# GpSimd adds the squares of an RMS norm by fours, and TensorE sums two tiles in place of eight

## The edit

For the blocks 0 to 3 of the norms 1 to 8, GpSimd adds the squares of the channel tiles 0 to 3, and those of 4 to 7, each with three additions of two operands: the partial sums lie in fp32 in two of the three buffers of `sgt`, and the last addition writes bf16 into the place of tile 0 or 4. TensorE then sums tiles 0 and 4 alone. Norm 0 and every norm's last block stay as they were. The additions stand in GpSimd's program behind the load of the first feed-forward weights (norm 2l+1), behind the load of the third projection of the next layer (norm 2l), and at its end (norm 8).

```diff
--- before.py
+++ after.py
@@ -630,8 +630,27 @@
     def pe_sums(e, N, bi, ring):
         n = BLKS[bi][1]
         b = ring.take(e, "nm_ln", N, bi)
-        e.wait_ge(*on("nm_sq", N, bi))
-        mm(e, b, n, [(onesB, sq[:, bi % 2, d, 0:n]) for d in range(DT)]).then_inc(*ev("nm_ps", N, bi))
+        added = pool_adds(N, bi)
+        e.wait_ge(*on(*(("nm_add", N, bi, 1, 2) if added else ("nm_sq", N, bi))))
+        mm(e, b, n, [(onesB, sq[:, bi % 2, d, 0:n]) for d in ((0, 4) if added else range(DT))]).then_inc(*ev("nm_ps", N, bi))
+
+    def pool_adds(N, bi):
+
+        return N > 0 and bi < NB - 1
+
+    def pool_squares(e, N):
+        for bi in range(NB - 1):
+            n = BLKS[bi][1]
+            e.wait_ge(*on("nm_sq", N, bi))
+            for i in range(3):
+                for half in range(2):
+                    acc, s = sgt[:, half, 0:n], sq[:, bi % 2, 4 * half:4 * half + 4, 0:n]
+                    if i:
+                        e.wait_ge(*on("nm_add", N, bi, half, i - 1))
+                    elif bi:
+                        e.wait_ge(*on("nm_add", N, bi - 1, half, 2))
+                    e.tensor_tensor(out=s[:, 0, :] if i == 2 else acc, in0=acc if i else s[:, 0, :], in1=s[:, i + 1, :],
+                                    op=ALU.add).then_inc(*ev("nm_add", N, bi, half, i))
 
     def act_root(e, N, bi):
         n = BLKS[bi][1]
@@ -1645,6 +1664,12 @@
                 if key == ("ffi", l, f0 + 2):
                     e.wait_ge(*on(*(("fo_ps", l, g - 1, NB - 1, DT - 1) if g else ("wo_ps", l, NB - 1, DT - 1))))
                     e.dma_start(out=wF[:, 0:DT * (f1 - f0) * 128], in_=wffo_d[l][:, f0 * 1024:f1 * 1024]).then_inc(*dv("wF", l, g))
+            if key == ("ffi", l, 0):
+                pool_squares(e, 2 * l + 1)
+            if key == ("proj", l, 5) and l:
+                pool_squares(e, 2 * l)
+            if n == len(order) - 1:
+                pool_squares(e, LAST)
             if key == ("ffi", l, 3):
                 after(e, ("sc_last", l, 1), *all_out("v", l), *all_out("x", l))
                 for dst, nm in ((new_cf, "v"), (new_pl, "x")):
```

## The computation

```python
def rmsnorm(x, g):
    xf = x.astype(f32)
    y = xf * lax.rsqrt(jnp.mean(xf * xf, axis=-1, keepdims=True) + RMS_EPS)
    return (y * g.astype(f32)).astype(x.dtype)

def trunk(x, ...):
    for i in range(DEPTH):                       # 4
        h = rmsnorm(x, norm1_g[i])
        proj = jnp.einsum('nld,de->nle', h, w_in[i])
        ...                                      # four mixers and their gates
        x = x + merged @ w_out[i]
        h2 = rmsnorm(x, norm2_g[i])
        g, up = jnp.split(h2 @ w_ffn_in[i], 2, axis=-1)
        x = x + (jax.nn.silu(g) * up) @ w_ffn_out[i]
    return rmsnorm(x, final_g), ...
```

## The kernel as it stood

| | before |
|---|---|
| median of three runs | 4320.44 us |
| lowest of them | 4309.3 us |
| the profiled execution: its time | 4314.32 us |
| the profiled execution: span of the slowest core | 4312.8 us |
| spans of the eight cores | 4287.9 to 4312.8 us |
| granted TensorE clock, mean of a core | 0.983 to 0.989 |
| TensorE busy (matmuls) | 4089.6 us, 95% |
| VectorE busy | 2177.1 us, 50% |
| ScalarE busy | 1286.4 us, 30% |
| GpSimd busy | 148.0 us, 3% |
| chain of waits that ended last | TensorE 83%, VectorE 7%, issue 3%, ScalarE 3%, DMA 3% |

### One profiled run, no edit

How to read it: one execution, slowest core, us unless ns; L and a number is a source line. 1 busy time by engine, 2 the same in 40 slices (tenths; PEclk the granted TensorE clock), 3 DMA queues, 4 the chain that set the end, 5 groups by cost and what they waited for, 6 DMA issues and landing times.

```text
span 4312.8 us, 66641 instructions; the slowest of 8 cores (4287.9 to 4312.8 us)
## 1 busy us (share of the span) xinstructions
PE 4089.6 (95%) x22448; PEld 2170.2 (50%) x22448; DVE 2177.1 (50%) x4635; ACT 1286.4 (30%) x2248; POOL 148.0 (3%) x281
## 2 busy tenths in 40 slices
PE   5889999999988999999998999999998899999998
PEld 2444555555544555555545455555554445555554
DVE  5576563443565665344356665433435665533224
ACT  4433332011353333210145433311024433320112
POOL 0000000000000000000000000000000000000000
PEclk9999999999999999999999999999999999999999
DMA  6622228214352224221245221512215422181222
GB/s 138 112 57 47 46 37 44 39 28 71 64 106 67 47 35 45 36 42 37 40 85 112 41 49 32 51 25 53 39 28 116 87 47 47 22 58 32 35 37 84
DMA packets 178103, 238.93 MB, mean 55 GB/s; under 512 B 47232, under 2 KB 144640, under 8 KB 175296
## 3 DMA queue, kind: packets, MB, share of 16 engines
q0 software_dynamic: 68816, 149.51, 25.3%
q1 hardware_dynamic: 108960, 85.16, 7.3%
HBM read 340.96 MB, written 44.35 MB: 89 GB/s over the span
## 4 chain that ended last, share of the span: by engine, by line
PE 83%; DVE 7%; issue 3%; ACT 3%; DMA 3%; DVEq 0%; SPq 0%; ACTq 0%; POOLq 0%
PE ps L387 82%; DVE arena L655 1%; DVE arena L755 1%; DMA arena<-scr_x 1%; ACT arena L627 1%; DVE arena L752 1%; DMA arena<-toep 1%; DVE arena L1175 1%; DMA arena<-xin 1%; DVE arena L1256 0%; DVE arena L990 0%; DVE arena L863 0%; ACT arena L1161 0%; PE ps L739 0%; PE ps L458 0%
## 5 line engine op out<-in xcount | busy, mean ns | idle before, releaser
L387 PE MATMUL ps<-arena 128*128 128x436 bf16 (+3 forms) x21808 | 4034.9, 347 | 129.5 <-ACT arena L627 49.9
L387 PEld LDWEIGHTS ps<-arena 128*128 128x128 bf16 x21808 | 2130.7, 98 | 2009.4 <-issue 242.1
L1234 DVE TENSOR_TENSOR arena<-arena,ps 128x436 bf16<-128x436 f32 (+1 forms) x440 | 266.5, 607 | 861.8 <-PE ps L387 853.2
L1225 ACT ACTIVATE arena<-ps 128x436 f32<-128x436 f32 (+1 forms) x440 | 234.3, 534 | 1450.7 <-PE ps L387 1450.5
L1161 ACT ACTIVATE arena<-ps,arena 128x436 f32<-128x436 f32 (+1 forms) x640 | 398.4, 624 | 743.8 <-PE ps L387 735.1
L1175 DVE TENSOR_TENSOR arena<-arena,ps 128x436 f32<-128x436 f32 (+3 forms) x640 | 388.1, 606 | 397.1 <-ACT arena L1161 374.0
L1256 DVE TENSOR_TENSOR arena<-arena,ps 128x436 f32<-128x436 f32 (+1 forms) x480 | 290.4, 606 | 299.5 <-PE ps L387 299.5
L1179 DVE TENSOR_TENSOR arena<-arena 128x436 bf16<-128x436 bf16 (+1 forms) x480 | 293.9, 612 | 85.6 <-DVE arena L1175 85.6
L655 DVE SCALAR_TENSOR_TENSOR arena<-arena 128x436 bf16<-128x436 f32 (+3 forms) x360 | 225.2, 665 | 102.6 <-ACT arena L644 102.2
L627 ACT ACTIVATE arena<-arena 128x436 bf16<-128x436 f32 (+1 forms) x360 | 168.9, 551 | 341.3 <-DVE arena L1204 175.0
L755 DVE SCALAR_TENSOR_TENSOR arena<-arena 128x64 f32<-128x64 f32 (+2 forms) x640 | 162.9, 296 | 33.8 <-DVE arena L752 0.5
(11 more groups left out here) (129 smaller groups left out, 933.4 us busy)
## 6 DMA issues: line engine op xcount, KB each, us to landing
arena<-wffi POOLq DMA_DIRECT2D x88, 512.0 KB, 5.2
arena<-wgate POOLq DMA_DIRECT2D x64, 640.0 KB, 6.9
arena<-wp POOLq DMA_DIRECT2D x28, 512.0 KB, 6.9
arena<-wffo POOLq DMA_DIRECT2D x8, 1792.0 KB, 13.6
arena<-toep POOLq DMA_DIRECT2D x16, 640.0 KB, 8.8
arena<-wout POOLq DMA_DIRECT2D x16, 512.0 KB, 7.1
arena<-wffo POOLq DMA_DIRECT2D x4, 2048.0 KB, 18.3
arena<-xin SPq DMA_DIRECT2D x8, 872.0 KB, 10.1
```

Source lines behind the costliest of these rows:

```text
L387: last = e.matmul(PS[:, b, 0:n], lhsT=lh, rhs=rh, start=(i == 0), stop=(i == len(pairs) - 1))
L1225: e.activation(out=sgt[:, s, 0:n], in_=PS[:, bank["sgf", l, f, bi], 0:n], func=AF.Silu).then_inc(*ev("sgf", l, f, bi))
L1234: e.tensor_tensor(out=ub[:, f - FGROUPS[g][0], c0:c0 + n], in0=sgt[:, slot["ub", l, f, bi], 0:n], in1=PS[:, bank["ub", l, f, bi], 0:n], op ...
```

## Forecast, written ahead of the run

The prediction took TensorE, busy 12.00 of 12 us in the feed-forward norm, as the bound. A gain of 26.6 us less 8 us of waits gave some -18 us: forecast 4303 us, range 4280 to 4335.

## Measured

New time over old: 1.0056, so slower.

| | before | after |
|---|---|---|
| median of seven runs | 4314.33 us | 4338.88 us |
| ratio to before, 95% interval | | 1.0056 [1.0043, 1.0069] |
| the profiled execution, its time | 4314.32 us | 4334.93 us |
| spans of the eight cores | 4287.9 to 4312.8 us | 4321.5 to 4333.3 us |
| TensorE busy, matmuls | 4089.6 us, 22448 | 4067.3 us, 22256 |

The kernel became slower by 0.56%, some 24 us. The ratios leave disturbed executions out, in which the cores of a die ran at a lower clock. TensorE has its 192 matmuls less, and is busy for 22 us less, in a span that is 20 us longer. At 185 ns each these matmuls were priced at 35.5 us. Most of the difference goes with the granted clock: its mean was 1.00 in all four feed-forward norms of the kernel before and 0.93 to 0.97 in those of the changed kernel on core 1, where TensorE now has gaps, and matmuls at the lower clock take longer.

What follows compares the result with a forecast made beforehand.

Steps and rivals of the forecast that it cites:

- 24 block norms keep their 1.11 us, 26.6 us: Gain on TensorE: 6 of 8 matmuls leave each of 32 block norms, 35.5 us; eight count nothing, so 26.6 us stay.
- VectorE has room, 9.11 us busy of 12: In the feed-forward norm's window VectorE is busy 9.11 of 12 us, so it was taken to have room.
- TensorE's 2.58 us behind the feed-forward norm are ScalarE's root behind the last block's squares: After the feed-forward stage TensorE idles 2.58 us until ScalarE's root, so the fourth blocks' saved matmuls count as nothing.
- An addition takes 1.1 us, six 6.7 us: GpSimd add between squares and sums: 1.02 us scaled from memsets, 1.1 us with semaphores, 6.7 us for six.
- The feed-forward norms wait 6 to 8 us for the additions: Price in the feed-forward norms: waits of 0.8 + 0.4 + 0.4 us, four times, 6 to 8 us in all.
- the w_out norms, which were to fit: Six additions of 6.7 us fit the room after w_out, 7.3 us for block 0 and 7.7 us later.
- The rival for a slower kernel: GpSimd and VectorE disturb each other, an add takes 1.5 us, blocks wait: 53 against 26.6 us, 4347 us; slower given 0.02.

## Review

### Why the prediction was wrong

The forecast was 4303 us, some 18 us below the 4320 us then on record for the kernel before (seven executions gave 4314 us), with 4335 us as the upper bound. The kernel took 4338.9 us, 0.56% more than before [0.43%, 0.69%]. The gain was forecast as 26.6 us and was 10.2; the price was forecast as 6 to 8 us of waits for the additions and was 31.0 us, none of it such a wait.

**The main cause.** GpSimd's additions run at the same time as VectorE's scale steps and slow them, and these scale steps lie in a loop of VectorE and ScalarE that paces the norm stages. With the additions running but no matmul waiting for them, the 32 gaps between the squares of neighbouring blocks took 416.6 us; with the additions left out 385.6 us; in the changed kernel 415.8 us; before the change 395.8 us. So the additions cost 31.0 us by running, the 192 matmuls gave back 10.2 us, and TensorE's wait for the additions cost nothing (-0.8 us): +20.0 us. With 2.4 us more in the feed-forward parts this is 22.4 of the measured 24 us. (The feed-forward parts took 1821.3 us before, 1823.7 in the changed kernel, 1824.1 without the additions and 1826.1 with the additions running but not waited for. In the changed kernel the 2.4 us are two stretches at half the granted clock, in parts that are 1.3 to 1.7 us longer than the same parts of cores without it.) These terms are read from the traces: the times of the two kernels in which no matmul waits for additions are too uncertain to show them, 1.0028 [0.9987, 1.0069] of the time before without the additions and 1.0103 [0.9992, 1.0213] with them running.

**How one sees the collision.** First the six additions of a norm's block 0, beside which VectorE has no scale step, then those of block 2, beside which it has five:

```profile
591.03 5.66 POOL L652 TENSOR_TENSOR arena<-arena 128x436 f32<-128x436 bf16 x6 [15.43 <-ACT arena L627]
...
616.95 7.14 POOL L652 TENSOR_TENSOR arena<-arena 128x436 f32<-128x436 bf16 x6 [7.31 <-ACT arena L627]
```

The six of block 0 one by one start at 591.03, 591.91, 592.78, 593.75, 594.72 and 595.68: the first two of six, with two bf16 operands, have 0.87 us each, the others, with an fp32 and a bf16 operand, 0.97 us. Now block 1, each line from a short window of its own (where x2 stands, the us are those of this addition and the next together); VectorE's first scale step comes at 605.36:

```profile
602.87 1.78 POOL L652 TENSOR_TENSOR arena<-arena 128x436 f32<-128x436 bf16 x2 [6.19 <-ACT arena L627]
603.74 1.88 POOL L652 TENSOR_TENSOR arena<-arena 128x436 f32<-128x436 bf16 x2
604.61 2.35 POOL L652 TENSOR_TENSOR arena<-arena 128x436 f32<-128x436 f32 x2
605.58 2.72 POOL L652 TENSOR_TENSOR arena<-arena 128x436 f32<-128x436 f32 x2
606.92 2.72 POOL L652 TENSOR_TENSOR arena<-arena 128x436 bf16<-128x436 f32 x2
608.27 1.38 POOL L652 TENSOR_TENSOR arena<-arena 128x436 bf16<-128x436 f32 x1
```

VectorE beside them (L674 is a scale step, L1223 a residual add from PSUM):

```profile
606.02 0.60 DVE L1223 TENSOR_TENSOR arena<-arena,ps 128x436 f32<-128x436 f32 x1
606.53 0.90 DVE L674 SCALAR_TENSOR_TENSOR arena<-arena 128x436 bf16<-128x436 f32 x1
607.36 0.60 DVE L1223 TENSOR_TENSOR arena<-arena,ps 128x436 f32<-128x436 f32 x1
607.88 0.90 DVE L674 SCALAR_TENSOR_TENSOR arena<-arena 128x436 bf16<-128x436 f32 x1
...
610.56 0.66 DVE L674 SCALAR_TENSOR_TENSOR arena<-arena 128x436 bf16<-128x436 f32 x1
611.14 0.60 DVE L1223 TENSOR_TENSOR arena<-arena,ps 128x436 f32<-128x436 f32 x1
```

Alone, such an addition (fp32 and bf16) starts every 0.97 us; beside scale steps every 1.34 us, and the pairs of scale step and residual add too start every 1.34 us in place of 1.10. The two go in lockstep. From 610.56 on, with the additions done, a scale step takes 0.66 us again. The residual adds stay at 0.60 us all the time. They differ from the scale steps in that one operand comes from PSUM. The Trainium skill, "SBUF — State Buffer", section "Who interferes with whom", says that a VectorE instruction with two SBUF inputs contends with a GpSimd instruction that reads SBUF, and one with at most one SBUF input, outside VectorE's two-port modes, does not. By that page this trace agrees on both sides, 0.90 against 0.67 us for the scale step and 0.60 against 0.60 us for the residual add. Which part of an instruction shuts the other engine out is not shown. Wholly one behind the other, an addition of 0.97 us and a scale step, which undisturbed has 0.58 us before the next instruction starts (610.56 to 611.14), would need 1.55 us, an estimate from these rows; the 1.34 us measured are shorter, so they overlap in part.

Point by point:

- *"24 block norms keep their 1.11 us, 26.6 us."* This step failed first. With the additions left out altogether and TensorE's 192 matmuls gone, the norms got 10.2 us shorter, all of it after w_out, and the feed-forward norms gained nothing, 189.7 us both times. The step took TensorE's 12.00 busy of 12 us as proof that TensorE paces the stage. But the loop (squares, root, six pairs of scale step and residual add, the next squares) takes 11.85 us and 64 matmuls take 11.84 us, so the loop could not be seen there.
- *"VectorE has room, 9.11 us busy of 12."* This step failed too, and is the one that turned the sign. The loop holds VectorE idle for about 3 us a block, until the root stands, and that idle time is no room: whatever makes the six scale steps and adds longer, makes the block longer. They went from 6.7 to 8.2 us, and the time between the squares of neighbouring blocks from 11.85 to 13.34 us. By six pairs of 1.34 in place of 1.10 us it would be 1.44 us; it was 1.49.
- *"TensorE's 2.58 us behind the feed-forward norm are ScalarE's root behind the last block's squares."* The wait was read rightly, its origin was not. It was in part the lag of the loop, kept in PSUM banks until the stage ended: with scale steps that begin at the fifth add in place of the third, in the kernel before, it is 0.89 us. The same lag stood between the squares of blocks 1 and 2, 13.31 us, in a feed-forward norm where a block has only 11.85 us of matmuls; a table load of 1.28 us had made the loop longer there. That gap stood in the trace of before and would have told of the loop.
- *"An addition takes 1.1 us, six 6.7 us."* The number came out, 1145 ns in the mean, and the groups of six of a norm's blocks 0 to 3 took 5.66, 6.77, 7.14 and 7.15 us. In part that was luck: the estimate was scaled from memsets and had no collision in it, and undisturbed the six take 5.66 us, 0.94 each; the rest of the 1.1 us is the collision. By the Trainium skill, "GPSIMD Engine Reference", section 3.1, 4497 ns for 2048 fp32 elements, an addition would be about 0.96 us, an estimate; undisturbed, the trace has 0.97 us with an fp32 and a bf16 operand, which agrees, and 0.87 us with two of bf16.
- *"The feed-forward norms wait 6 to 8 us for the additions."* They waited 21.1 us, and the w_out norms, which were to fit, 12.5 us; together 33.6 us in 22 waits. But it cost nothing: with the same additions running and no wait for them, the norms were 0.8 us longer, not shorter. With a chain of DMAs of about the same latency in place of the additions, TensorE waited 24.2 us for it and the 32 gaps were 387.1 us, 1.5 more than without it.
- *The rival for a slower kernel*, that GpSimd and VectorE disturb each other, named the right cause with the wrong path: it would have made the additions 1.5 us long and TensorE wait. They were 1.15 us long, and VectorE was what was late. Its 4347 us lie nearer to the 4338.9 than the forecast, by another path.

With GpSimd's additions in and VectorE's scale steps begun two residual adds later, the loop is two pairs shorter, and the kernel is faster than the kernel before, 0.9967 [0.9952, 0.9982]; with the later scale steps alone it is 0.9978 [0.9965, 0.9992]. So the additions can be had without loss. What cost the time was where they ran, beside the one stretch of VectorE's program that could not take it.

What stays open: why the granted clock falls for a stretch in some feed-forward parts of every kernel that has the 192 matmuls less, and in none without them; and how large the additions' gain is in time once the loop is open, 13.2 us in the norms less 4.5 us behind them by the traces, but within the intervals of the two ratios.

### What to carry to other kernels

An engine that is busy in every window need not pace the stage: when a loop over other engines is as long as its work, both look right, and work taken off the busy engine gives nothing. Look for the loop before pricing a change: measure the period between two equal events of neighbouring blocks (here the squares), look for a block whose period in the profile before is longer than the busiest engine's work in it, and follow one period around, idle times included. Before giving work to an idle GpSimd, look for VectorE instructions with two SBUF inputs beside it on a path that counts, here the scale steps at 0.90 in place of 0.67 us; and a long list of waits for the new engine is no proof that it costs time, since a wait may stand where another would have stood.

### What the hardware showed that I had not expected

- GpSimd additions and VectorE's scale steps with two SBUF inputs run in lockstep at 1.34 us a pair; alone the addition (fp32 and bf16 operands) starts every 0.97 us and a scale step with its residual add takes 1.10 us. VectorE's add with one operand in PSUM stays at 0.60 us, and ScalarE's squares at 552 ns (551 before).
- The collision costs both: undisturbed, in a norm's block 0, an addition with an fp32 operand is 1000 ns long; over all blocks the additions took 910 ns in the mean for the first two of six, 1240 ns for the next two and 1285 ns for the last two.
- Behind a feed-forward norm, whose products go through seven PSUM banks, TensorE waited 2.58 us, and 0.89 us once the loop was shorter. In a window of the norm itself it was busy 12.00 of 12 us, although the squares of two blocks came 13.31 us apart there: the banks let it run ahead of a late VectorE by more than a microsecond, and the lag appears as one wait at the stage's end.
- Of the feed-forward parts, those with a short stretch at half the granted clock took 1.3 to 1.7 us more than the same parts without (458.8 against 457.3 us, and 450.4 against 449.1), on every core of the changed kernel.
